# A hybrid SSM and attention block on one Trainium2 core: the order of the last stage, with block states multiplied one block ahead

## The chip, the cores and the metric

The kernel runs on one core of one Trainium2 chip as a single launch. The metric is device microseconds of an execution; the time before is the median of three runs. A profiled execution gives the trace that all rows below come from. Its engines are TensorE (PE; PEld is its weight load), VectorE (DVE), ScalarE (ACT), GpSimd (POOL) and SyncE (SP). Everything is 32-bit floating point.

## The reference

Three layers are computed for one sequence of T = 512 positions and width D = 1024: an attention layer and a gated MLP layer, each with a feed-forward part, and then a hybrid layer. Only the end of the hybrid layer matters here:

```python
attn = nsa_attention(...) * silu(z_a)          # 512 columns, 8 heads
y = s5_mixer(u, ...)                           # 512 columns: 32 groups of 16 channels, 64 complex states each
y = gelu(y)
y = y * sigmoid(y @ glu_w + glu_b)
ssm = y * silu(z_s)
x = x + gate * (concatenate([attn, ssm]) @ w_out)
```

`s5_mixer` is a linear recurrence over time, `s[t] = lam * s[t-1] + b @ u[t]`, `y[t] = real(c @ s[t]) + d * u[t]`, with a complex diagonal `lam` for each group and state.

## The kernel before, in words

Every engine has one instruction stream, written out by hand in the order in which it is to run; engines wait for each other through semaphores that count up (`sem(...)`, `wait_ge`). A product in full precision is three matmuls (`three`, L557) of operands that ScalarE and VectorE split into a high and a low part (`split`, L1246 and L1818).

The recurrence is cut into chunks of L = 8 positions, so NCH = 64 chunks, and the 32 groups into NBLK = 4 blocks of GB = 8 groups. For a block these steps follow each other:

- POOL loads the block's tables: `Gt`, `Er`, `Ei`, `r8` (L536, semaphore `tab_in`), `Hc`, `Hs` (L537) and the Toeplitz matrices `Tz` (L538, both `out_in`). There are two buffers. Block 1 waits for the end of the attention's scores, block b of 2 and 3 for `y_mm` b - 1, the end of `outputs(b - 2)`.
- `states(blk)` (TensorE, L1093): the inputs of each chunk times `Gt`, the state that each chunk adds; 8 products into one PSUM bank, semaphore `x_full`.
- `swap(blk)` (ScalarE, L1702 and L1703): the two halves of that bank, exchanged, into the tile `wst`; it waits for `st_done` of the block before, since `wst` is read until then.
- `recurrence(blk)` (VectorE, L2692 to L2702): rotate, eight scans over the chunks (L2696), and the two products `v_a` and `v_b` (L2701, L2702). The two products overwrite what `outputs(blk - 1)` reads and wait for `y_mm` blk. `v_b` counts `st_done`.
- `outputs(blk)` (TensorE, L1155, L1157, L1159): `UT` times `Tz` plus `v_a` times `Hc` plus `v_b` times `Hs`; it waits for `out_in` and for `st_done` blk + 1, and counts `y_mm`.
- `gelu_y(blk)` (ScalarE, L1759) writes `y_nat` and counts `yn_gelu`; for two blocks at a time `turn_y(pair)` (TensorE, L777) transposes it and `turned_y(pair)` (VectorE, L2794) copies it out. Then `high_y`, `low_y` split it for the gating product (L1212), which is followed by the sigmoid, the mix and the last half of `w_out`.

Between these steps stand eight `attention_part(o)`: the attention's half of `w_out` for one tile of 128 output columns, 12 matmuls each, added to `xT` by VectorE (L2785). Part 4 needs the second slab of weights; the gating weights take the buffer of parts 0 to 3.

The order on TensorE before is: `outputs(0)`, part 0, `states(1)`, parts 1 and 2, `outputs(1)`, `states(2)`, `turn_y(0)`, parts 3 and 4, `outputs(2)`, `states(3)`, parts 5 and 6, `outputs(3)`, part 7, `turn_y(1)`, gating product. Each product takes the next of eight PSUM banks in turn (`bank()`) and waits until as many banks have been freed (`acc_free`, counted by VectorE through `free`) that its own is among them.

`states(0)`, `swap(0)` and the recurrence of block 0 stand inside the loop over the 64 units of the attention before it (`NUH`), at the loop steps STATES_0, SWAP_0 and RECURRENCE_0. In a step s of that loop TensorE transposes the probabilities of unit s - 6 (L1113), ScalarE copies them to `h_pt` (L1730), and TensorE multiplies the units s - 8 and s - 7 by the values (L1124, semaphore `ho_full`). `h_pt` is a ring of three tiles, so that copy u waits for the product that read unit u - 3. The first layer's attention has a ring of four (`a_pt`, L1478). After the loop's products a compressed part (L1083) is added, VectorE gates it (L2768) and ScalarE and VectorE split it into `o_hi` and `o_lo`, which part 0 reads.

Of the kernel before, what the change touches and what calls it, by code (L numbers as in the profile page):

```python
# [8 lines left out]
ACT = mybir.ActivationFunctionType  # L9
AX = mybir.AxisListType  # L10

P = 128
T = 512
# [72 lines left out]
def program(nc, I, out, tab_d, tz_d):  # L86
    ctx = ExitStack()
    with ctx:
# [14 lines left out]
        def at(name, offset, shape, dt=F32):  # L103
            size = 4 * math.prod(shape[1:])
            assert ARENA + offset + size <= nc.sbuf_usable_end, (name, offset, size)
            return nc.alloc_sbuf_tensor_at(name, shape, dt, offset=ARENA + offset)
# [6 lines left out]
        K = 1024  # L113
# [91 lines left out]
        hk = at("hk", 40 * K, [P, 2, T])  # L205
        hv = at("hv", 44 * K, [P, TT, 256])
        h_p = at("h_p", 48 * K, [P, 8, T])
        h_pt = at("h_pt", 64 * K, [P, 3, T])
        h_gate = at("h_gate", 70 * K, [P, T])
        o_hi = at("o_hi", 72 * K, [P, 4, T], F32R)  # L210
        o_lo = at("o_lo", 0, [P, 4, T], F32R)
# [38 lines left out]
        U = at("U", placed[0], [NCH, GB, L * CH])  # L250
        gT = seq("gT", [N_BR * H_HEADS, T])
        hT = seq("hT", [2 * CMP_PAD, 2, 256])
        z_t = seq("z_t", [P, T])
        assert placed[0] <= 109 * K, placed

        placed[0] = 44 * K
# [122 lines left out]
        CMP_STEPS = {step: (n // 2, n % 2) for n, step in enumerate((6, 14, 25, 31, 36, 42, 47, 53))}  # L379
        CMP_SCALE = {step + 4: i for step, (i, part) in CMP_STEPS.items() if part == 0}  # L380
        OUT_STEPS = {16 * i + 22: i for i in range(4)}
        STATES_0, SWAP_0, RECURRENCE_0 = NUH + 1, NUH + 3, NUH + 3
        ZA_STEPS = {16 * i + SIDE_H.starts[1] + 3: i for i in range(4)}
        H_USES = sorted([*SIDE_H.starts, KCT_STEP, *U_STEPS, *CMP_STEPS])
        H_READ = len(SIDE_A.starts) + 1 + H_USES.index(SIDE_H.starts[-1]) + 1
# [156 lines left out]
        def _(pe):  # L542
# [553 lines left out]
            for s in range(NUH + 7):  # L1096
                if s < NUH and s % 2 == 0:
                    i, it, br, _ = UNITS_H[s]
                    n, ts = P * (it + 1), slice(it * P, (it + 1) * P)
                    if s >= 2:  # L1100
                        pe.wait_ge(sem("hs_done"), s - 1)
                    for g in range(H_GROUPS):
                        r = slice(HD * g, HD * g + HD)
                        last = mm(ps[(s + g) % 3][:, 0:n], hqr[r, i, ts], hk[r, br - 1, 0:n], start=True, stop=True)  # L1104
                    last.then_inc(sem("hs_full"), 1)
                u = s - 6
                if 0 <= u < NUH:
                    n = P * (UNITS_H[u][1] + 1)
                    pe.wait_ge(sem("hp_ready"), u + 1)
                    if u >= 2:  # L1110
                        pe.wait_ge(sem("hpt_ready"), u - 1)
                    for j in range(0, n, P):
                        last = nc.tensor.transpose(ps[3 + u % 2][:, j:j + P], h_p[:, u % 8, j:j + P], ident[:])  # L1113
                    last.then_inc(sem("ht_full"), 1)
                u = s - 8
                if u >= 0 and s % 2 == 0:
                    i, it, br, _ = UNITS_H[u]
                    pe.wait_ge(sem("hpt_ready"), u + 2)
                    if u % 16 == 0 and i >= 2:
                        pe.wait_ge(sem("hxo_gated"), i - 1)  # L1120
                    for j in range(it + 1):
                        for g in range(H_GROUPS):
                            vc = slice((br - 1) * P + g * HD, (br - 1) * P + (g + 1) * HD)
                            last = mm(ps[5 + i % 2][HD * g:HD * g + HD, it * P:(it + 1) * P], hv[:, j, vc],  # L1124
                                      h_pt[:, (u + g) % 3, j * P:(j + 1) * P], start=it == 0 and br == 1 and j == 0, stop=False, skip_group_check=True)
                    last.then_inc(sem("ho_full"), 1)
                if s in OUT_STEPS:
                    compressed_out(OUT_STEPS[s])
                if s == STATES_0:
                    pe.wait_ge(sem("hs_done"), NUH)  # L1130
                    states(0)
                side(SIDE_H, s, pair_h)
                if s == KCT_STEP:
                    pe.wait_ge(sem("kcn_done"), 1)
                    pe.wait_ge(sem("side_free"), base[0])
                    base[0] += 1
                    nc.tensor.transpose(ps[7][:, 0:CMP_PAD], kcn[:].rearrange("n g d -> n (g d)"), ident[0:CMP_PAD, 0:CMP_PAD])\
                      .then_inc(sem("kct_full"), 1)
                if s in U_STEPS:
                    turn_u(*U_STEPS[s])  # L1140
                if s in CMP_STEPS:
                    compressed(*CMP_STEPS[s])
# [41 lines left out]
                    transposes([y_nat[pair][:, i, :] for i in range(4 * half, 4 * half + 4)], "yt_full")  # L1184

            outputs(0)
            c.add("bank", 5)
            attention_part(0)
            states(1)
            attention_part(1)  # L1190
            attention_part(2)
            outputs(1)
            states(2)
            turn_y(0)
            attention_part(3)
            attention_part(4)
            outputs(2)
            states(3)
            attention_part(5)
            attention_part(6)  # L1200
            outputs(3)
# [32 lines left out]
        def _(act):  # L1234
# [470 lines left out]
            for s in range(NUH + 10):  # L1705
# [19 lines left out]
                if 0 <= u < NUH:  # L1725
                    n = P * (UNITS_H[u][1] + 1)
                    act.wait_ge(sem("ht_full"), u + 1)
                    if u >= 3:
                        act.wait_ge(sem("ho_full"), (u - 3) // 2 + 1)
                    A(h_pt[:, u % 3, 0:n], ps[3 + u % 2][:, 0:n], ACT.Copy).then_inc(sem("hpt_ready"), 1)  # L1730
                if s < NUH:
                    n = P * (UNITS_H[s][1] + 1)
                    act.wait_ge(sem("hs_done"), s + 1)
# [31 lines left out]

            to(1)
            gelu_y(0)
            to(8)
            swap(1)
            to(11)  # L1770
            gelu_y(1)
            to(12)
            swap(2)
            split()
            high_y(0)
            to(17)
            gelu_y(2)
            to(18)
            swap(3)
            to(21)  # L1780
            gelu_y(3)
            split()
            high_y(1)
            to(25)
            assert first % 8 == 0
            c.add("full", 6)
            c.add("slab", 2)
# [12 lines left out]
        def _(dve):  # L1800
# [882 lines left out]
            V.tensor_reduce(kst[:, 0:2], kcsq[:], AX.X, ALU.add).then_inc(sem("kc_red"), 1)  # L2683
            dve.wait_ge(sem("gts_done"), 1)

            def recurrence(blk):

                t = tables(s5_t[blk % 2])
                dve.wait_ge(sem(f"tab_in{blk % 2}"), 16 * (blk // 2 + 1))
# [5 lines left out]
                freed()  # L2695
                step(*[V.tensor_tensor_scan(wst[:, g, :], t["r8"][:, g:g + 1].to_broadcast([P, NCH]), v_c[:, g, :],  # L2696
                                            0.0, ALU.mult, ALU.add) for g in range(GB)])
                if blk:
                    dve.wait_ge(sem("y_mm"), blk)

                step(tt(v_a[:, :, 1:], wst[:, :, 0:NCH - 1], t["Er"][:, :, 0:NCH - 1], ALU.mult))  # L2701
                tt(v_b[:, :, 1:], wst[:, :, 0:NCH - 1], t["Ei"][:, :, 0:NCH - 1], ALU.mult).then_inc(sem("st_done"), 1)  # L2702

            for s in range(NUH + 11):
# [54 lines left out]
                    step(stt(za[:, i, :], z_t[:], 1.0, za[:, i, :], ALU.add, ALU.mult))  # L2759
                if s == RECURRENCE_0:  # L2760
                    step(V.memset(v_a[:, :, 0:1], 0.0), V.memset(v_b[:, :, 0:1], 0.0))
                    recurrence(0)
                if s - 2 in OUT_STEPS:
                    i = OUT_STEPS[s - 2]
                    dve.wait_ge(sem("c_out"), i + 1)
# [41 lines left out]
                tt(zs[:, ct, :], zs[:, ct, :], yT[:, ct, :], ALU.mult).then_inc(sem("yz_done"), 1)  # L2807

            split()
            y_free(0, 6)  # L2810
            attention_part(0)
            recurrence(1)
            attention_part(1)
            attention_part(2)
            y_free(1)
            recurrence(2)
            turned_y(0)
            split()
            for ct in range(2):
                low_y(ct)  # L2820
                gate_y(ct)
            attention_part(3)
            attention_part(4)
            y_free(2)
            recurrence(3)
            attention_part(5)
            attention_part(6)
            y_free(3)
# [136 lines left out]
```

## Time and profile before

| | |
|---|---|
| median of 3 runs | 1770.91 us (1770.57 to 1771.04) |
| profiled execution, its own time | 1771.28 us |
| its span, first to last instruction | 1769.5 us |
| granted TensorE clock, mean | 0.994 |
| last stage, from the first `outputs` to the gating product | 1685.1 to 1732.2 us |

Times in the rows are microseconds from the start of the span. In a timeline a row has start, duration, engine, line, operation, out<-in and how many instructions were merged; in brackets stands how long the engine was idle before it and who ended that. In the chain that ended last a row is a piece of the one chain of work and waits that leads to the last instruction; "issue" is time for which the profile shows no releaser. The granted clock is a share of 2.4 GHz; half of it is 1.2 GHz.

### The profile page before, as it was taken

The page shows a single profiled execution, that of the slowest core. Times are in us where ns is not written, and L with a number is a line of the kernel's source. Part 1 is how long each engine was busy: PE and PEld are TensorE (multiplying, and loading weights), DVE is VectorE, ACT ScalarE, POOL GpSimd, SP SyncE. Part 2 cuts the span into 40 slices and gives each one's busy share as a digit, 9 for nine tenths or more (in the row PEclk, how much of TensorE's full clock was granted, in tenths as well). Part 3 has the DMA queues.
Part 4 walks back from the last instruction along what each step waited for, and adds up shares of the span by engine and source line. Part 5 has one row for each costly group of instructions (what it writes and reads, how often), then busy time and mean ns, then how long its engine had stood idle before and what let it go on. Part 6 is the DMA issues. An engine that isn't in the chain of part 4 may idle for free.

```text
span 1769.5 us, 24066 instructions
## 1 busy us (share of the span) xinstructions
PE 1711.4 (97%) x9233; PEld 1409.6 (80%) x9233; DVE 1207.2 (68%) x2381; ACT 688.7 (39%) x1100; POOL 122.2 (7%) x230
## 2 busy tenths in 40 slices
PE   4999999999999999999999999999999999999989
PEld 3777769888888898888888889888888887866677
DVE  7778666876467658877566557866476658866675
ACT  4324674523242335663232335322332342366632
POOL 0001102001100100000001001011001100000000
PEclk9999999999999999999999999999999999999999
DMA  9355314435333523335535323445344522410341
GB/s 379 123 178 191 112 48 170 144 119 182 125 120 119 181 72 143 119 143 190 190 111 187 131 95 112 158 128 203 119 143 131 190 72 96 152 39 25 146 177 48
DMA packets 47166, 243.87 MB, mean 138 GB/s; under 512 B 7248, under 2 KB 7408, under 8 KB 28368
## 3 DMA queue, kind: packets, MB, share of 16 engines
q1 hardware_dynamic: 25136, 157.46, 24.8%
q0 software_dynamic: 21920, 84.92, 14.1%
q8 instruction: 73, 1.20, 0.3%
q14 instruction: 37, 0.30, 0.0%
HBM read 229.23 MB, written 13.12 MB: 137 GB/s over the span
## 4 chain that ended last, share of the span: by engine, by line
PE 81%; DVE 12%; ACT 3%; issue 2%; DMA 2%; DVEq 0%; SPq 0%; ACTq 0%
PE ps L557 71%; DVE w_lo L1818 3%; PE ps L983 1%; ACT w_hi L1246 1%; DVE ada_first L2315 1%; PE ps L791 1%; DMA ada_raw<-in_ada 1%; DVE pre L2049 1%; PE ps L1124 1%; PE ps L1113 1%; DVE ada_raw L1956 1%; PE ps L800 1%; PE ps L814 1%; PE ps L1104 1%; DMA xT<-in_xT 0%
## 5 line engine op out<-in xcount | busy, mean ns | idle before, releaser
L557 PE MATMUL ps<-h_hi,w_hi 128*128 128x512 f32 (+1 forms) x1008 | 378.5, 376 | 5.7 <-DVE w_lo L1818 3.1
L1818 DVE TENSOR_TENSOR w_lo<-w_raw,w_hi 128x2048 fp32r<-128x2048 f32 x128 | 293.3, 2291 | 123.1 <-ACT w_hi L1246 122.8
L557 PE MATMUL ps<-h_lo,w_hi 128*128 128x512 f32 (+1 forms) x1008 | 372.8, 370 | 0.0
L1246 ACT ACTIVATE w_hi<-w_raw 128x2048 fp32r<-128x2048 f32 x128 | 244.5, 1910 | 329.3 <-PE ps L557 303.9
L557 PE MATMUL ps<-h_hi,w_lo 128*128 128x512 f32 (+1 forms) x1008 | 372.5, 370 | 0.0
L557 PEld LDWEIGHTS ps<-h_hi,w_hi 128*128 128x128 f32 x1008 | 190.6, 189 | 41.3 <-issue 4.5
L557 PEld LDWEIGHTS ps<-h_hi,w_lo 128*128 128x128 f32 x1008 | 190.5, 189 | 32.1
L557 PEld LDWEIGHTS ps<-h_lo,w_hi 128*128 128x128 f32 x1008 | 190.7, 189 | 30.2
L557 PE MATMUL ps<-hid_hi,w_hi 128*128 128x512 f32 (+1 forms) x576 | 211.3, 367 | 0.0
L557 PE MATMUL ps<-hid_hi,w_lo 128*128 128x512 f32 (+1 forms) x576 | 210.6, 366 | 0.0
L557 PE MATMUL ps<-hid_lo,w_hi 128*128 128x512 f32 (+1 forms) x576 | 210.5, 366 | 0.0
L557 PE MATMUL ps<-w_hi,h_hi 128*128 128x512 f32 (+1 forms) x400 | 155.0, 388 | 16.1 <-DVE h_lo L2335 9.1
L557 PE MATMUL ps<-w_lo,h_hi 128*128 128x512 f32 (+1 forms) x400 | 152.1, 380 | 0.0
L557 PE MATMUL ps<-w_hi,h_lo 128*128 128x512 f32 (+1 forms) x400 | 152.1, 380 | 0.0
L1956 DVE CUSTOM_DVE_ANT_0 ada_raw<-ada_raw,cond 128x1024 f32<-128x1024 f32 x104 | 125.5, 1221 | 16.8 <-DMA ada_raw<-in_ada 15.8
L557 PEld LDWEIGHTS ps<-hid_lo,w_hi 128*128 128x128 f32 x576 | 108.7, 189 | 17.6
L557 PEld LDWEIGHTS ps<-hid_hi,w_hi 128*128 128x128 f32 x576 | 108.6, 189 | 17.6
L557 PEld LDWEIGHTS ps<-hid_hi,w_lo 128*128 128x128 f32 x576 | 108.6, 189 | 17.4
L465 POOL DMA_DIRECT2D ada_raw<-in_ada x104 | 55.5, 534 | 794.9 <-DVE mod_s L1956 789.4
L1543 ACT ACTIVATE relu<-ps 128x512 f32<-128x512 f32 x56 | 33.5, 599 | 191.7 <-PE ps L557 191.4
L1980 DVE SCALAR_TENSOR_TENSOR xT<-ps,mod,xT 128x512 f32<-128x512 f32 x64 | 47.6, 749 | 83.0 <-PE ps L557 82.7
L557 PEld LDWEIGHTS ps<-w_hi,h_hi 128*128 128x128 f32 x400 | 77.2, 193 | 33.4 <-DVE w_lo L1818 8.3
(428 smaller groups left out, 2611.5 us busy)
## 6 DMA issues: line engine op xcount, KB each, us to landing
w_raw<-in_slabs SPq DMA_DIRECT2D x133, 1024.0 KB, 4.8
ada_raw<-in_ada POOLq DMA_DIRECT2D x104, 512.0 KB, 5.1
s_tables<-s_tab POOLq DMA_DIRECT2D x4, 2180.0 KB, 8.3
ada_first<-in_ada SPq DMA_DIRECT2D x16, 512.0 KB, 15.2
st_raw<-in_slabs SPq DMA_DIRECT2D x5, 1024.0 KB, 4.9
s_t<-s_tables POOLq DMA_DIRECT2D x4, 1152.0 KB, 8.5
s_t<-s_tables POOLq DMA_DIRECT2D x4, 1028.0 KB, 6.5
a_bias<-in_a_bias POOLq DMA_DIRECT2D x16, 256.0 KB, 3.3
```

The lines of the kernel that those rows point to most:

```text
L465: gp.dma_start(ada_raw[:, k % 2, :], I["ada"][k]).then_inc(sem(f"ada_in{k % 2}"), 16)
L557: last = mm(o, l, r, start=start and n == 0, stop=stop and n == 2, skip_group_check=resumed)
L791: last = mm(ps[(s + j) % 3][:, 0:n], q, k, start=True, stop=True)
L800: last = nc.tensor.transpose(ps[3 + u % 2][:, j:j + P], a_p[:, u % 8, j:j + P], ident[:])
L814: last = mm(ps[5 + i % 2][HD * par:HD * par + HD, it * P:(it + 1) * P], value(UNITS_A[u + par], j), a_pt[:, (u + par) % 4, j * P:(j + 1) * ...
L983: last = mm(b[:, t * P:(t + 1) * P], b_v[:, t, gm * P:(gm + 1) * P], b_ws[:, gm // 3, :], start=True, stop=True)
L1104: last = mm(ps[(s + g) % 3][:, 0:n], hqr[r, i, ts], hk[r, br - 1, 0:n], start=True, stop=True)
L1246: A(w_hi[s][:], w_raw[:, s, :], ACT.Copy).then_inc(sem("hi_done"), 1)
L1543: A(relu[:, g % 2, :], b[:], ACT.Relu).then_inc(sem("relu_done"), 1)
L1818: tt(w_lo[s][:], w_raw[:, s, :], w_hi[s][:].bitcast(F32), ALU.subtract).then_inc(sem("lo_done"), 1)
L1956: V.tensor_tensor_reduce(out=w, in0=w, in1=cond[:, which, :], scale=1.0, scalar=0.0, op0=ALU.mult, op1=ALU.add, accum_out=mod_s[:, o:o + 1 ...
L1980: free(stt(xT[:, o, :], b[:], mod[:, g + o:g + o + 1], xT[:, o, :], ALU.mult, ALU.add))
```

## The change

The states of block 2 are multiplied in front of `outputs(1)`, those of block 3 in front of `outputs(2)`. VectorE's `recurrence` is cut in two, `scans` and `turned_states`, so that the scans of a block can run before the outputs of the block in front of it are done; ScalarE's swaps and VectorE's other steps follow the new order. The swap of block 0 stands one loop step earlier. `h_pt` becomes a ring of four tiles, and `z_t` moves to another place in SBUF. Five banks that were left out at the start are used, and one (`c.add("bank")`) is left out later.

```diff
@@ -205,7 +205,6 @@
         hk = at("hk", 40 * K, [P, 2, T])
         hv = at("hv", 44 * K, [P, TT, 256])
         h_p = at("h_p", 48 * K, [P, 8, T])
-        h_pt = at("h_pt", 64 * K, [P, 3, T])
         h_gate = at("h_gate", 70 * K, [P, T])
         o_hi = at("o_hi", 72 * K, [P, 4, T], F32R)
         o_lo = at("o_lo", 0, [P, 4, T], F32R)
@@ -250,7 +249,8 @@
         U = at("U", placed[0], [NCH, GB, L * CH])
         gT = seq("gT", [N_BR * H_HEADS, T])
         hT = seq("hT", [2 * CMP_PAD, 2, 256])
-        z_t = seq("z_t", [P, T])
+        h_pt = [at(f"h_pt{n}", (64 + 2 * n) * K, [P, T]) for n in range(3)] + [seq("h_pt3", [P, T])]
+        z_t = at("z_t", 96 * K + 512, [P, T])
         assert placed[0] <= 109 * K, placed
 
         placed[0] = 44 * K
@@ -379,7 +379,7 @@
         CMP_STEPS = {step: (n // 2, n % 2) for n, step in enumerate((6, 14, 25, 31, 36, 42, 47, 53))}
         CMP_SCALE = {step + 4: i for step, (i, part) in CMP_STEPS.items() if part == 0}
         OUT_STEPS = {16 * i + 22: i for i in range(4)}
-        STATES_0, SWAP_0, RECURRENCE_0 = NUH + 1, NUH + 3, NUH + 3
+        STATES_0, SWAP_0, RECURRENCE_0 = NUH + 1, NUH + 2, NUH + 3
         ZA_STEPS = {16 * i + SIDE_H.starts[1] + 3: i for i in range(4)}
         H_USES = sorted([*SIDE_H.starts, KCT_STEP, *U_STEPS, *CMP_STEPS])
         H_READ = len(SIDE_A.starts) + 1 + H_USES.index(SIDE_H.starts[-1]) + 1
@@ -1122,7 +1122,7 @@
                         for g in range(H_GROUPS):
                             vc = slice((br - 1) * P + g * HD, (br - 1) * P + (g + 1) * HD)
                             last = mm(ps[5 + i % 2][HD * g:HD * g + HD, it * P:(it + 1) * P], hv[:, j, vc],
-                                      h_pt[:, (u + g) % 3, j * P:(j + 1) * P], start=it == 0 and br == 1 and j == 0, stop=False, skip_group_check=True)
+                                      h_pt[(u + g) % 4][:, j * P:(j + 1) * P], start=it == 0 and br == 1 and j == 0, stop=False, skip_group_check=True)
                     last.then_inc(sem("ho_full"), 1)
                 if s in OUT_STEPS:
                     compressed_out(OUT_STEPS[s])
@@ -1184,18 +1184,18 @@
                     transposes([y_nat[pair][:, i, :] for i in range(4 * half, 4 * half + 4)], "yt_full")
 
             outputs(0)
-            c.add("bank", 5)
             attention_part(0)
             states(1)
             attention_part(1)
             attention_part(2)
+            c.add("bank")
+            states(2)
             outputs(1)
-            states(2)
-            turn_y(0)
             attention_part(3)
             attention_part(4)
+            turn_y(0)
+            states(3)
             outputs(2)
-            states(3)
             attention_part(5)
             attention_part(6)
             outputs(3)
@@ -1725,9 +1725,9 @@
                 if 0 <= u < NUH:
                     n = P * (UNITS_H[u][1] + 1)
                     act.wait_ge(sem("ht_full"), u + 1)
-                    if u >= 3:
-                        act.wait_ge(sem("ho_full"), (u - 3) // 2 + 1)
-                    A(h_pt[:, u % 3, 0:n], ps[3 + u % 2][:, 0:n], ACT.Copy).then_inc(sem("hpt_ready"), 1)
+                    if u >= 4:
+                        act.wait_ge(sem("ho_full"), (u - 4) // 2 + 1)
+                    A(h_pt[u % 4][:, 0:n], ps[3 + u % 2][:, 0:n], ACT.Copy).then_inc(sem("hpt_ready"), 1)
                 if s < NUH:
                     n = P * (UNITS_H[s][1] + 1)
                     act.wait_ge(sem("hs_done"), s + 1)
@@ -1765,23 +1765,23 @@
 
             to(1)
             gelu_y(0)
+            to(3)
+            swap(1)
+            to(7)
+            swap(2)
             to(8)
-            swap(1)
-            to(11)
             gelu_y(1)
-            to(12)
-            swap(2)
             split()
+            to(13)
+            swap(3)
             high_y(0)
+            to(14)
+            gelu_y(2)
             to(17)
-            gelu_y(2)
-            to(18)
-            swap(3)
-            to(21)
             gelu_y(3)
             split()
             high_y(1)
-            to(25)
+            to(21)
             assert first % 8 == 0
             c.add("full", 6)
             c.add("slab", 2)
@@ -2683,7 +2683,7 @@
             V.tensor_reduce(kst[:, 0:2], kcsq[:], AX.X, ALU.add).then_inc(sem("kc_red"), 1)
             dve.wait_ge(sem("gts_done"), 1)
 
-            def recurrence(blk):
+            def scans(blk):
 
                 t = tables(s5_t[blk % 2])
                 dve.wait_ge(sem(f"tab_in{blk % 2}"), 16 * (blk // 2 + 1))
@@ -2695,9 +2695,12 @@
                 freed()
                 step(*[V.tensor_tensor_scan(wst[:, g, :], t["r8"][:, g:g + 1].to_broadcast([P, NCH]), v_c[:, g, :],
                                             0.0, ALU.mult, ALU.add) for g in range(GB)])
+
+            def turned_states(blk):
+
+                t = tables(s5_t[blk % 2])
                 if blk:
                     dve.wait_ge(sem("y_mm"), blk)
-
                 step(tt(v_a[:, :, 1:], wst[:, :, 0:NCH - 1], t["Er"][:, :, 0:NCH - 1], ALU.mult))
                 tt(v_b[:, :, 1:], wst[:, :, 0:NCH - 1], t["Ei"][:, :, 0:NCH - 1], ALU.mult).then_inc(sem("st_done"), 1)
 
@@ -2759,7 +2762,8 @@
                     step(stt(za[:, i, :], z_t[:], 1.0, za[:, i, :], ALU.add, ALU.mult))
                 if s == RECURRENCE_0:
                     step(V.memset(v_a[:, :, 0:1], 0.0), V.memset(v_b[:, :, 0:1], 0.0))
-                    recurrence(0)
+                    scans(0)
+                    turned_states(0)
                 if s - 2 in OUT_STEPS:
                     i = OUT_STEPS[s - 2]
                     dve.wait_ge(sem("c_out"), i + 1)
@@ -2807,22 +2811,27 @@
                 tt(zs[:, ct, :], zs[:, ct, :], yT[:, ct, :], ALU.mult).then_inc(sem("yz_done"), 1)
 
             split()
-            y_free(0, 6)
+            y_free(0)
             attention_part(0)
-            recurrence(1)
+            scans(1)
+            turned_states(1)
             attention_part(1)
             attention_part(2)
+            free(V.engine_nop())
+            c.add("bank")
+            scans(2)
             y_free(1)
-            recurrence(2)
+            turned_states(2)
+            attention_part(3)
+            attention_part(4)
             turned_y(0)
+            scans(3)
+            y_free(2)
+            turned_states(3)
             split()
             for ct in range(2):
                 low_y(ct)
                 gate_y(ct)
-            attention_part(3)
-            attention_part(4)
-            y_free(2)
-            recurrence(3)
             attention_part(5)
             attention_part(6)
             y_free(3)
```

## Rows read from the trace of the kernel before

**Rows 1.** The page, engines: busy time, share of the span, instructions.

```profile
PE 1711.4 (97%) x9233; PEld 1409.6 (80%) x9233; DVE 1207.2 (68%) x2381; ACT 688.7 (39%) x1100; POOL 122.2 (7%) x230
```

**Rows 2.** The chain that ended last, 1684 to 1736: start us, us, what.

```profile
1684.14 0.69 DVE v_b L2702
...
1685.08 0.44 PE ps L1155 x4
...
1689.43 3.05 PE ps L557 x12
1692.48 1.73 PE ps L1093 x16
...
1699.76 0.96 issue
1700.72 0.44 PE ps L1155 x4
...
1703.56 1.93 PE ps L1093 x16
1705.49 0.88 PE ps L777 x8
1706.37 5.48 PE ps L557 x24
1711.85 0.49 issue
...
1722.64 2.88 issue
...
1728.36 2.97 PE ps L557 x12
...
1732.21 4.19 PE ps L557 x19
```

**Rows 3.** Timeline of VectorE, blocks 1 and 3: start us, us, instruction [idle before].

```profile
1695.56 0.69 DVE L2692 TENSOR_TENSOR v_c<-ps,s_t 128x512 f32<-128x512 f32 x1 [2.29 <-ACT wst L1703]
...
1699.93 0.68 DVE L2702 TENSOR_TENSOR v_b<-wst,s_t 128x504 f32<-128x504 f32 x1
...
1724.74 0.68 DVE L2702 TENSOR_TENSOR v_b<-wst,s_t 128x504 f32<-128x504 f32 x1
```

**Rows 4.** Busy time by windows of 2 us; the column after POOL is TensorE's granted clock.

```profile
1686.00:1688.00 2.00, 2.00 (x26) 2.00 (x24) 1.88 (x2) 1.97 (x3) 0.00 (x0) 0.55 0.03 8
1688.00:1690.00 2.00, 2.00 (x16) 1.62 (x13) 1.01 (x1) 1.98 (x2) 0.27 (x1) 0.60 0.00 0
```

**Rows 5.** Timeline at the end of the attention: ScalarE, VectorE, TensorE.

```profile
1676.42 0.60 ACT L1730 ACTIVATE h_pt<-ps 128x512 f32<-128x512 f32 x1 [1.68 <-PE ps L1113]
1677.81 0.60 ACT L1730 ACTIVATE h_pt<-ps 128x512 f32<-128x512 f32 x1 [0.80 <-PE ps L1113]
1678.43 0.59 ACT L1702 ACTIVATE wst<-ps 64x512 f32<-64x512 f32 x1
...
1679.77 0.69 DVE L2692 TENSOR_TENSOR v_c<-ps,s_t 128x512 f32<-128x512 f32 x1 [4.86 <-ACT wst L1703]
...
1680.83 1.09 PE L1124 MATMUL ps<-h_pt,hv 128*64 128x128 f32 x16 [0.69 <-ACT h_pt L1730]
...
1685.08 0.44 PE L1155 MATMUL ps<-Tz,UT 128*64 128x128 f32 x4 [2.07 <-DVE v_b L2702]
```

**Rows 6.** Block 3's issue on POOL; landings, issues of 1671.5 and 1703.5.

```profile
1703.86 0.53 POOL L536 DMA_DIRECT2D s_t<-s_tables  x1 [12.56 <-PE ps L1159]
...
s_t<-s_tables POOLq DMA_DIRECT2D x1, 1028.0 KB, 7.7
...
s_t<-s_tables POOLq DMA_DIRECT2D x1, 1028.0 KB, 5.3
```

**Rows 7.** Groups by line and shape, ScalarE: count, busy us, mean ns, idle before.

```profile
L1478 ACT ACTIVATE a_pt<-ps 128x512 f32<-128x512 f32 x16 | 9.5, 596 | 6.4 <-PE ps L800 6.2
...
L1730 ACT ACTIVATE h_pt<-ps 128x512 f32<-128x512 f32 x16 | 9.5, 596 | 7.7 <-PE ps L1113 7.7
```

## The prediction

> **What bounds the kernel now.** I read the page first: TensorE is busy for 1711.4 us, 97% of the span [rows 1]. The engine table therefore leaves little to take, and only a stage with holes in it can give time back. The chain that ended last, read over the stage that the diff edits, shows them [rows 2]. From the first `outputs` at 1685.08 to the gating product at 1732.21 the chain is TensorE alone, apart from three pieces of "issue": 0.96, 0.49 and 2.88 us, each right in front of an `outputs` (L1155); in front of the first `outputs` it runs over VectorE instead (the recurrence of block 0). What is "issue" there? The VectorE timeline tells: the last product of a recurrence (`v_b`, L2702) ends at 1699.93 + 0.68 = 1700.61 and at 1725.42 [rows 3], and TensorE starts 0.11 and 0.10 us later, at 1700.72 and 1725.52. All three holes, and the one ahead of the first `outputs`, are a wait for `st_done`. The reader should see the cause in the order: `states` of a block is multiplied *behind* the `outputs` of the block before, and only two attention parts (5.48 us, 24 products) cover swap and recurrence, whose VectorE part alone is 1700.61 - 1695.56 = 5.05 us [rows 3].
>
> The fourth loss is the clock. `outputs(0)` takes 1689.43 - 1685.08 = 4.35 us, `outputs(1)` the same work in 1703.56 - 1700.72 = 2.84 us [rows 2]; the granted clock is 0.55 and 0.60 of full in 1686 to 1690 [rows 4], so about half of it passed at 1.2 instead of 2.4 GHz. Ahead of it TensorE had stood still for 2.07 us in front of that `outputs` and for 0.69 us just before [rows 5].
>
> **The change, part by part.**
>
> *SWAP_0 one step earlier.* ScalarE copies the states of block 0 between `h_pt` 60 and 61 instead of behind 61. `h_pt` 60 ends at 1676.42 + 0.60 = 1677.02; VectorE now starts 1679.77 - 1678.43 = 1.34 us after the first copy does (two copies of 0.59 and the way to VectorE), so it will start at about 1677.04 + 1.34 = 1678.38 in place of 1679.77 [rows 5]: 1.39 us earlier, and `v_b` ends at 1684.83 - 1.39 = 1683.44 [rows 2]. What is queued behind the swap on ScalarE is `h_pt` 61: 1678.27 instead of 1677.81, 0.46 us late, and TensorE's last attention products, which wait for `h_pt`, move by as much. They and the compressed part end at 1685.08 - 2.07 = 1683.01 now [rows 5] and at about 1683.45 then, level with `v_b`. So `outputs(0)` starts near 1683.7, a gain of **1.4 us** (with the reaction of 0.25 us that it has now; bounds 0.9, if the delay of 0.46 comes on top, and 1.6, with the reaction of 0.11 of the other three).
>
> *Clock.* The hole ahead of `outputs(0)` shrinks to about 0.25 us. I take the low stretch as gone: 4.35 - 2.84 = 1.51, and 0.3 of the first attention part (3.05 against 5.48 / 2 = 2.74) [rows 2], **1.8 us**. Bounds: 0 (it stays, or comes at another place of the stage) and 1.8. I take the upper end, since what stood before the fall is nearly all removed.
>
> *`states(2)` ahead of `outputs(1)`.* It adds nothing to TensorE (16 matmul records, 1.73 us behind wide products, 1.93 behind `outputs`) but stands as cover in front of the wait. `states(1)` ends at S; swap and recurrence end 1.34 + 5.05 = 6.4 us later [rows 3, 5]; TensorE has two parts and `states(2)`, 5.48 + 1.73 = 7.21 us of work, until `outputs(1)` [rows 2]. The wait of **0.96 us** goes, with 0.8 us to spare.
>
> *`scans(2)` before `y_free(1)`, `turned_states(2)` behind.* Blocks 2 and 3 now have whole stages as cover: from the end of `states(2)` to `outputs(2)` lie `outputs(1)` 2.84, two parts 5.48, the turn 0.88 and `states(3)` 1.93, 11.1 us, against 6.4 of swap, scans and products (a spare of 4.7, less the two attention additions that stand ahead of the scans on VectorE). `states(3)` to `outputs(3)`: 2.84 + 5.48 = 8.3 us against 6.4. So **0.49 and 2.88 us** go; the second has 1.9 us to spare. No VectorE instruction is added beyond an empty one that frees a bank; all are moved.
>
> *POOL's queue.* It still loads blocks 2 and 3 after `y_mm` 1 and 2, but `states(3)` now follows `outputs(1)` after two parts and a turn, 5.48 + 0.88 = 6.36 us. The issue stood 1703.86 - 1703.56 = 0.30 us behind the end of `outputs(1)`, and the load of block 3 landed 5.3 us later; one that shared the queues with another block's load took 7.7 [rows 6]. 0.30 + 5.3 = 5.6: 0.76 us to spare; 0.30 + 7.7 = 8.0: a wait of 1.6. In the new order no other large load is in flight at that moment (the weights of the last product follow splits at other times), so I take the nearer row and **0**, bounds 0 and 1.6. The Trainium skill (DMA: Bandwidth & Descriptors, Anatomy of one DMA) fits such a load as 2.0 us plus bytes over 436 GB/s, an estimated 4.4 us for these 1028 KB, which would leave 1.7 us to spare, and by it rival A would fall away. The landings of 5.3 and 7.7 us are both longer than that and decide here.
>
> *Splits, banks, `turn_y(0)`, ScalarE's new order.* The gating weights are split by VectorE behind `turned_states(3)`, under the two parts ahead of `outputs(3)`; the bank counts ask only for work that ends microseconds before. Cost 0; the cover is those products, and if it were too thin, the split would be late for the gating product.
>
> *Fourth probability tile.* No cost, no gain. Copy u waits for its transpose, and TensorE issues that behind the products that freed tile u - 3, so the dropped wait never ended last. A ring of three tiles (L1730) and the first attention's ring of four (L1478) show 596 ns for the same copy, and both wait for transposes alone [rows 7].
>
> **Sum.** 1.4 + 1.8 + 0.96 + 0.49 + 2.88 = 7.5 us. Behind the gating product everything keeps its distance to the last turn, so the end moves by as much. The profiled execution took 1771.28 us (span 1769.5); less 7.5 is 1763.8. The median, 1770.91, lies 0.37 lower: **1763.4 us**.
>
> **The rivals.**
>
> *A. The tables of block 3 come late.* For it: a spare of 0.76 us is small beside landings that differ by 2.4 us. Against: the slow ones overlapped other loads. The whole chain behind `states(3)` moves by 1.6: 1765.0. Chance 0.17.
>
> *B. The low clock stays or moves.* For it: after a hole of 2.88 us the fourth `outputs` took 1728.36 - 1725.52 = 2.84 us, full speed [rows 2], so the length of a hole alone doesn't decide, and the new order still has holes of about 0.7 us before the last attention products. Against: the large hole is gone. 1.8 us are not gained: 1765.2. Chance 0.15. With A as well: 1766.8, chance 0.03.
>
> *C. The cause of the wait is another.* If `outputs` waited for its own tables (`out_in`) and not for `st_done`, 0.96 + 0.49 + 2.88 = 4.3 us would stay: 1767.7. Against it: 0.11 and 0.10 us behind `v_b`. Chance 0.07.
>
> *D. Slower.* TensorE now goes from short groups to short groups (outputs, states, turns) without a rest, and if it fell to half clock again and again in them, each stretch like that of 1686 to 1690 would cost 1.8 us. The forecast counts none, so n of them end at 1763.4 + 1.8 n: the change loses from five on (1772.4), and with seven it ends at 1776.0. Against: the same groups from 1700 to 1732 now run at full clock throughout. The Trainium skill (TensorE: Matmul & The Clock Gate, A second HAM failure mode) describes a kernel whose TensorE pauses shortly between groups of matmuls and swings between the two levels. The trace has one such fall in this stage and none in the groups of `outputs(1)` to `outputs(3)`. Chance 0.04.
>
> **How the numbers follow.** Forecast 0.54, A 0.17, B 0.15, A and B 0.03, C 0.07, D 0.04. The low end adds what the bounds leave to 7.5: 0.2 at the first start, 0.2 if `states(3)` takes 1.73, and 0.34 by which the fastest run (1770.57) lies below the median, together 0.74, with 0.2 more for overlaps that the timeline rounds away: 1762.4. The high end takes in A with B, 1766.8. About 0.2% (3.5 us) is what a measurement of this kernel can tell from no change; forecast, A, B and both are beyond it (4.1 or more): 0.89 faster; C (3.2) is within it: 0.07; D is slower: 0.04.
>
> **What would show it.** Right: no "issue" piece before any L1155 in the chain; `outputs(0)` begins near 1683.7 and takes about 2.85 us at granted clock 1.0; the gating product begins near 1724.6. Each step wrong: a wait on TensorE at L1093 for the load of block 3 (A), a stretch at half clock between 1680 and 1725 (B, D), a hole before L1155 that ends without a `v_b` just ahead of it (C), `h_pt` copies other than 596 ns for the widest (the fourth tile).

## The result, and the profile after

| | before | after |
|---|---|---|
| median | 1770.57 us (5 runs, 1769.37 to 1771.04) | 1761.81 us (5 runs, 1758.62 to 1763.58) |
| profiled execution / its span | 1771.28 / 1769.5 us | 1758.62 / 1756.8 us |
| mean granted clock | 0.994 | 0.998 |

The ratio is 0.9948, 95% interval 0.9938 to 0.9959: 8.8 us faster in the medians. The forecast of faster was right; the time lies 1.6 us under the forecast of 1763.4 and 0.6 us under the range.

The chain that ended last, of the kernel after, over the edited stage (start us, us, what), answers to [rows 2]:

```profile
1678.35 0.22 issue
1678.57 0.44 PE ps L1155 x4
...
1681.41 2.99 PE ps L557 x12
1684.40 1.73 PE ps L1093 x16
1686.13 5.54 PE ps L557 x24
1691.67 1.73 PE ps L1093 x16
1693.40 0.37 PE ps L1155 x4
...
1702.72 1.73 PE ps L1093 x16
1704.46 0.37 PE ps L1155 x4
...
1712.90 0.37 PE ps L1155 x4
...
1719.49 4.25 PE ps L557 x19
```

The three "issue" pieces of 0.96, 0.49 and 2.88 us are gone: each L1155 follows straight on L1093 or L557. `outputs(0)` takes 1681.41 - 1678.57 = 2.84 us. From its start to the gating product it is 40.92 us, before 1732.21 - 1685.08 = 47.13 [rows 2].

The timeline of the kernel after at the end of the attention (TensorE, ScalarE, VectorE; then POOL's load for block 3), to be read against [rows 5] and [rows 6]:

```profile
1668.92 1.90 PE L1093 MATMUL ps<-UT,s_t 128*128 128x64 f32 x16
...
1671.30 0.60 ACT L1730 ACTIVATE h_pt<-ps 128x512 f32<-128x512 f32 x1 [1.69 <-PE ps L1113]
1671.92 0.59 ACT L1702 ACTIVATE wst<-ps 64x512 f32<-64x512 f32 x1
...
1673.15 1.09 ACT L1730 ACTIVATE h_pt<-ps 128x512 f32<-128x512 f32 x2
...
1673.26 0.69 DVE L2692 TENSOR_TENSOR v_c<-ps,s_t 128x512 f32<-128x512 f32 x1 [3.46 <-ACT wst L1703]
...
1678.57 0.44 PE L1155 MATMUL ps<-Tz,UT 128*64 128x128 f32 x4 [0.22 <-DVE v_b L2705]
...
1691.85 0.68 DVE L2705 TENSOR_TENSOR v_b<-wst,s_t 128x504 f32<-128x504 f32 x1
...
1696.48 0.53 POOL L536 DMA_DIRECT2D s_t<-s_tables  x1 [13.20 <-PE ps L1159]
```

The landing of that last load (KB, us from issue to landing):

```profile
s_t<-s_tables POOLq DMA_DIRECT2D x1, 1028.0 KB, 5.3
```

Here everything stands about 5 us earlier than before *already ahead of the change*: the copy of `h_pt` 60 starts at 1671.30 instead of 1676.42 [rows 5], 5.12 us. Relative to it the stage behaves as forecast: VectorE starts 1.96 us after that copy (3.35 before), `outputs(0)` 7.27 us after it (8.66 before). The rest of the span is 85.5 us against 93.1, 7.6 less, and the sum had said 7.5. With the 5.12 us added, `outputs(0)` begins at 1683.69 and the gating product at 1724.61, where 1683.7 and 1724.6 were forecast. That the two agree so closely is in part luck: the profiled execution before had one stretch at half clock in this stage, the one that the sum counts, and another execution of the same kernel had two (before_again, below).

Where do the 5.12 us come from? Windows of the two kernels (us, busy time of PE, PEld, DVE, ACT, POOL, then granted clock, DMA share, GB/s). The kernel before:

```profile
672.00:676.00 4.00, 4.00 (x13) 3.22 (x12) 0.00 (x0) 0.00 (x0) 0.00 (x0) 0.57 0.91 315
1082.00:1086.00 4.00, 4.00 (x21) 4.00 (x22) 0.33 (x1) 0.00 (x0) 0.08 (x1) 0.57 0.93 337
1444.00:1448.00 4.00, 4.00 (x14) 3.15 (x13) 0.00 (x0) 0.00 (x0) 0.00 (x0) 0.59 0.79 262
```

The kernel after, in the same parts of the work:

```profile
670.00:676.00 6.00, 5.08 (x24) 4.26 (x25) 2.50 (x6) 1.29 (x4) 0.00 (x0) 1.00 0.65 233
1080.00:1086.00 6.00, 5.95 (x50) 5.95 (x51) 3.85 (x11) 2.44 (x6) 0.18 (x1) 1.00 0.90 347
1440.00:1448.00 8.00, 8.00 (x37) 6.66 (x38) 4.57 (x12) 2.96 (x7) 0.00 (x0) 1.00 0.38 131
```

The execution before had three stretches at 1.2 GHz ahead of the stage, this one none: 5.12 / 3 = 1.7 us each. Was that the change, or chance?

### The profile page after: what moved, and what is told of

Read it like the earlier page. It is cut to its first block, busy times and chain, and to the rows that moved or that the text cites. A ratio compares the mean times of both kernels' runs of the same rounds, so it can differ in the third digit from the quotient of the medians.

```text
span 1756.8 us, 24065 instructions
## 1 busy us (share of the span) xinstructions
PE 1704.5 (97%) x9233; PEld 1403.9 (80%) x9233; DVE 1207.6 (69%) x2381; ACT 688.9 (39%) x1100; POOL 122.3 (7%) x230
## 4 chain that ended last, share of the span: by engine, by line
PE 82%; DVE 11%; ACT 3%; issue 2%; DMA 2%; DVEq 0%; SPq 0%; ACTq 0%
PE ps L557 72%; DVE w_lo L1818 3%; PE ps L983 1%; ACT w_hi L1246 1%; PE ps L1124 1%; PE ps L791 1%; DVE pre L2049 1%; PE ps L1113 1%; DMA ada_raw<-in_ada 1%; DVE ada_raw L1956 1%; PE ps L800 1%; PE ps L814 1%; PE ps L1104 1%; DVE ada_first L2315 1%; DMA xT<-in_xT 0%
## 5 line engine op out<-in xcount | busy, mean ns | idle before, releaser
L557 PE MATMUL ps<-h_hi,w_hi 128*128 128x512 f32 (+1 forms) x1008 | 378.1, 375 | 5.7 <-DVE w_lo L1818 3.0
L557 PE MATMUL ps<-h_lo,w_hi 128*128 128x512 f32 (+1 forms) x1008 | 372.4, 369 | 0.0
L557 PE MATMUL ps<-h_hi,w_lo 128*128 128x512 f32 (+1 forms) x1008 | 372.0, 369 | 0.0
L557 PEld LDWEIGHTS ps<-h_hi,w_hi 128*128 128x128 f32 x1008 | 190.0, 189 | 41.2 <-issue 4.5
L557 PEld LDWEIGHTS ps<-h_hi,w_lo 128*128 128x128 f32 x1008 | 190.0, 188 | 32.3
L557 PEld LDWEIGHTS ps<-h_lo,w_hi 128*128 128x128 f32 x1008 | 190.1, 189 | 30.1
L557 PE MATMUL ps<-hid_hi,w_hi 128*128 128x512 f32 (+1 forms) x576 | 211.4, 367 | 0.0
L557 PE MATMUL ps<-hid_hi,w_lo 128*128 128x512 f32 (+1 forms) x576 | 210.6, 366 | 0.0
L557 PE MATMUL ps<-hid_lo,w_hi 128*128 128x512 f32 (+1 forms) x576 | 210.6, 366 | 0.0
L557 PE MATMUL ps<-w_hi,h_hi 128*128 128x512 f32 (+1 forms) x400 | 153.9, 385 | 16.0 <-DVE h_lo L2335 10.0
L557 PE MATMUL ps<-w_lo,h_hi 128*128 128x512 f32 (+1 forms) x400 | 150.8, 377 | 0.0
L557 PE MATMUL ps<-w_hi,h_lo 128*128 128x512 f32 (+1 forms) x400 | 150.5, 376 | 0.0
L557 PEld LDWEIGHTS ps<-hid_hi,w_hi 128*128 128x128 f32 x576 | 108.6, 189 | 17.6
L557 PEld LDWEIGHTS ps<-hid_lo,w_hi 128*128 128x128 f32 x576 | 108.7, 189 | 17.4
L557 PEld LDWEIGHTS ps<-hid_hi,w_lo 128*128 128x128 f32 x576 | 108.6, 189 | 17.5
L557 PEld LDWEIGHTS ps<-w_hi,h_hi 128*128 128x128 f32 x400 | 76.3, 191 | 33.2 <-DVE w_lo L1818 8.2
```

What stands on the lines that cost most here:

```text
L557: last = mm(o, l, r, start=start and n == 0, stop=stop and n == 2, skip_group_check=resumed)
```

## The experiments

In all of them "stage" is the span less the start of the first product of `states(0)`, and a "low stretch" is one at half clock. (The clock also reads low in the last 2 us of some spans, behind TensorE's last product, where nothing waits for it; that is not counted.) Of before that product stands in TensorE's timeline as

```profile
1674.04 1.90 PE L1093 MATMUL ps<-UT,s_t 128*128 128x64 f32 x16
```

which makes 1769.5 - 1674.04 = 95.46 us; after it is 1756.8 - 1668.92 = 87.88 us. The profiles, with the times of all runs:

| kernel | stage, us | low stretches in it | `outputs(0)` / `outputs(3)`, us | median (range) of the runs, us | ratio to before, 95% interval |
|---|---|---|---|---|---|
| before | 95.46 | 1 | 4.35 / 2.85 | | |
| before_again | 97.15 | 2 | 4.52 / 4.51 | 1770.08 (1766.40 to 1771.62) | 1.000, 0.9991 to 1.0009 |
| swap_only | 94.13 | 1 | 2.85 / 4.51 | 1766.93 (1766.19 to 1769.85) | 0.9987, 0.9978 to 0.9996 |
| order_only | 89.27 | 0 | 2.84 / 2.85 | 1763.75 (1762.79 to 1765.60) | 0.9967, 0.9955 to 0.9979 |
| after_again | 87.96 | 0 | 2.84 / 2.84 | 1761.26 (1759.61 to 1764.10) | 0.9955, 0.9941 to 0.9968 |
| after_third | 87.89 | 0 | 2.84 / 2.85 | 1762.59 (1760.92 to 1763.91) | 0.9960, 0.9946 to 0.9973 |
| fill_holes | 93.70 | 0 | 2.84 / 2.84 | 1767.82 (1764.62 to 1769.12) | 0.9986, 0.9977 to 0.9995 |
| fill_first | 95.44 | 1 | 2.84 / 4.50 | 1769.44 (1768.01 to 1771.76) | 0.9998, 0.9989 to 1.0007 |
| fill_last | 93.66 | 0 | 2.84 / 2.84 | 1767.70 (1766.18 to 1770.96) | 0.9989, 0.9980 to 0.9998 |
| tile_only | 95.49 | 1 | 2.84 / 4.51 | 1769.78 (1768.03 to 1772.38) | 0.9999, 0.9990 to 1.0008 |
| swap_first | 87.22 | 0 | 2.84 / 2.84 | 1760.77 (1759.06 to 1764.09) | 0.9949, 0.9936 to 0.9962 |
| swap_first_again | 87.14 | 0 | 2.84 / 2.84 | 1761.28 (1759.53 to 1764.02) | 0.9949, 0.9936 to 0.9963 |
| tables_last | 100.36 | 2, long | 2.84 / 2.85 | 1774.31 (1767.09 to 1776.51) | 1.0016, 1.0006 to 1.0027 |

The kernel before, run beside them, had medians of 1769.70, 1769.88 and 1770.03 us on the three chips (22, 29 and 21 runs, 1767.74 to 1772.52).

**before_again** and **after_again**: no edit.

> The kernel before, unchanged, once more. Theory (the change gives 7.5 us in its own stage; the 5.1 us that the profiled execution after gained ahead of it are three half-clock stretches which an execution has or has not, whatever the kernel): ratio 1.000, executions that differ by whole stretches of about 1.7 us, and a profile in which the stage from the first product of states(0) to the end of the span takes 95.5 us, wherever the stretches ahead of it lie. Rival (the change itself removed those three stretches): this kernel has them in every execution, all within 2 us of 1770.5.

> The changed kernel, once more. Theory: the stage from the first product of states(0) to the end takes 87.9 us again, and the executions differ by whole stretches of 1.7 us, between about 1758.5 and 1764. Rival (the change removes the stretches ahead of its stage): all executions near 1758.6.

The unchanged kernel has low stretches elsewhere this time. Windows of before_again over its stage:

```profile
1684.00:1688.00 4.00, 4.00 (x44) 3.83 (x40) 2.89 (x2) 3.95 (x4) 0.00 (x0) 0.58 0.01 4
1724.00:1728.00 4.00, 4.00 (x46) 4.00 (x48) 1.21 (x2) 0.00 (x0) 0.00 (x0) 0.61 0.00 0
```

`outputs(0)` has its stretch, and `outputs(3)`, behind the hole of 2.88 us, has one too, which the first profile had not; the stage is 97.15 - 95.46 = 1.69 us longer. Ahead of the stage this execution has two (near 312 and 674 us), the changed kernel in after_again two (672, 1444), in after_third two (312, 674). So the stretches ahead come and go in both kernels: the rival that the change removed them falls. My own expectation of 95.5 us for the stage of before was too simple; the two profiles have one stretch and two.

**swap_only**:

```diff
-        STATES_0, SWAP_0, RECURRENCE_0 = NUH + 1, NUH + 3, NUH + 3
+        STATES_0, SWAP_0, RECURRENCE_0 = NUH + 1, NUH + 2, NUH + 3
```

> The kernel before with SWAP_0 one step earlier and nothing else. Theory: outputs(0) starts 1.4 us earlier against states(0), the hole ahead of it shrinks from 2.07 to about 0.25 us and the half-clock stretch in outputs(0) goes: stage 95.5 - 1.4 - 1.8 = 92.3 us, time 3.2 us less than before. Rival (the hole does not cause the low clock): stage 94.1 us, outputs(0) again 4.35 us.

The chain that ended last of swap_only (the pieces of waiting only):

```profile
1680.01 0.22 issue
...
1693.30 0.96 issue
...
1705.39 0.51 issue
...
1716.21 2.86 issue
```

`outputs(0)` starts 9.65 us after `states(0)` instead of 11.04: 1.39 us earlier, as forecast, at full clock. The other three waits stand as they were, and behind the longest a low stretch now sits in `outputs(3)` (4.51 us), which makes the stage 94.13 us. That is the number of the rival (94.1), but not for its reason: `outputs(0)` takes 2.85 us and not 4.35. One profile can't tell whether the hole brought the stretch; fill_holes below can. The median is 2.8 us below the kernel before, 3.2 were expected. Its windows:

```profile
1680.00:1684.00 4.00, 3.78 (x53) 3.49 (x53) 3.26 (x3) 3.20 (x3) 0.64 (x2) 1.00 0.01 4
1719.00:1723.00 4.00, 3.93 (x42) 3.96 (x44) 1.29 (x2) 0.00 (x0) 0.00 (x0) 0.57 0.00 0
```

**order_only**: the changed kernel with `SWAP_0` at `NUH + 3` and the ring of three tiles.

> The new order of states, outputs and scans, without the earlier swap and without the fourth tile. Theory: the waits of 0.96, 0.49 and 2.88 us ahead of outputs(1) to outputs(3) go, the first hole of 2.07 us and the half-clock stretch in outputs(0) stay: stage 95.5 - 4.3 = 91.2 us, time 4.3 us less. Rival (the low clock goes with the order): 89.4 us.

TensorE's timeline and one window of order_only:

```profile
1685.57 0.44 PE L1155 MATMUL ps<-Tz,UT 128*64 128x128 f32 x4 [2.07 <-DVE v_b L2705]
```

```profile
1685.00:1689.00 4.00, 3.43 (x51) 3.20 (x52) 3.30 (x4) 3.02 (x3) 0.29 (x1) 1.00 0.02 4
```

The hole of 2.07 us is there again, in front of the same `outputs(0)`, and this time the clock does not fall, though my theory had expected that it would; the stage comes out near the rival's 89.4 us. But the order is not what kept the clock up: tile_only and fill_last have the old order and a hole of 2.07 and 1.96 us, and `outputs(0)` takes 2.84 us in both. The stage, 89.27 us, is 1.39 longer than that of the changed kernel, which is the swap's share. The median is 5.95 us below the kernel before, where 4.3 were expected. Without low stretches the stage of before is 95.46 - 1.69 = 93.77, so the order is worth 93.77 - 89.27 = 4.50 us; the waits alone were 4.33.

**fill_holes, fill_first, fill_last**: the kernel before, with products put in front of the wait for `v_b`. They end before it and write only what `outputs` overwrites.

```diff
-                pe.wait_ge(sem("st_done"), blk + 1)
                 b = bank()
+                for g in range((8, 0, 0, 12)[blk]):
+                    mm(b[:, g % GB * NCH:(g % GB + 1) * NCH], t["Gt"][:, g % GB, :], UT[:, blk * GB + g % GB, :], start=True, stop=True)
+                pe.wait_ge(sem("st_done"), blk + 1)
```

fill_first has `(8, 0, 0, 0)`, fill_last `(0, 0, 0, 12)`.

> The kernel before, with products like those of states (8 of them, 1.73 us) put in front of outputs(0)'s wait and 12 (2.6 us) in front of outputs(3)'s; outputs overwrites them. Nothing else moves, so the waits end when they did and TensorE only works where it stood still. Theory (the holes of 2.07 and 2.88 us are where the half-clock stretches of this stage come from, in most executions and not in all): no stretch in the stage, which takes 93.8 us in every execution, and a median 2 to 3 us below the kernel before, without a wait removed. Rival (the low clock has nothing to do with the holes): median as before, stage 95.5 or 97.2 us in the profile.

> The kernel before with the 8 products in front of outputs(0)'s wait alone. Theory: each hole brings a half-clock stretch in a part of the executions; by the earlier runs the first hole costs about 1.3 us on average: median about 1.3 us below the kernel before, outputs(0) in 2.84 us, the hole of 2.88 us still followed by a stretch in most executions. Rival (only the later hole counts): as before.

> The kernel before with the 12 products in front of outputs(3)'s wait alone. Theory: the second hole costs about 1.3 us on average: median about 1.3 us below the kernel before, outputs(3) in 2.84 us. Rival (only the first hole counts, as the profiled execution alone would say): as before.

TensorE's timeline of fill_holes (the added products are L1151, `outputs` begins at L1157):

```profile
1682.41 1.90 PE L1151 MATMUL ps<-UT,s_t 128*128 128x64 f32 x16
1684.45 0.44 PE L1157 MATMUL ps<-Tz,UT 128*64 128x128 f32 x4
...
1720.32 2.79 PE L1151 MATMUL ps<-UT,s_t 128*128 128x64 f32 x24
1723.28 0.44 PE L1157 MATMUL ps<-Tz,UT 128*64 128x128 f32 x4 [0.17 <-DVE v_b L2704]
```

More work, no wait removed, and 2.1 us less (1769.88 - 1767.82): the holes do bring the low clock, and the rival falls. The filling itself takes nothing off that shows: the stage is 93.70 us, that of before without low stretches 93.77. fill_last alone gives 2.3 us (1770.03 - 1767.70, interval 0.4 to 3.5), fill_first 0.6 (interval from 1.9 less to 1.2 more: not told from nothing); I had expected 1.3 for each. So the hole in front of `outputs(3)` seems to cost more than the one in front of `outputs(0)`, but the two intervals overlap, and this is not shown. TensorE's timeline of fill_first shows the clock falling inside it (0.42 becomes 0.70):

```profile
1721.83 0.44 PE L1157 MATMUL ps<-Tz,UT 128*64 128x128 f32 x4 [2.89 <-DVE v_b L2704]
...
1722.77 0.70 PE L1159 MATMUL ps<-s_t,v_a 128*64 128x128 f32 x4
```

**tile_only**: the kernel before with the new `h_pt` and `z_t` alone.

> The kernel before with the fourth tile for turned probabilities and the new place of z_t, and nothing else. Theory (the dropped wait never ended last): ratio 1.000, the attention loop and the stage unchanged (93.8 us and 1.7 for each half-clock stretch in it), widest copy 596 ns. Rival (the tile carries a part of the 8.5 us): 1 us or more faster.

Ratio 0.9999. ScalarE's group of the widest copy in tile_only (count, busy us, mean ns, idle before), 595 ns against 596 [rows 7]:

```profile
L1730 ACT ACTIVATE h_pt<-ps 128x512 f32<-128x512 f32 x16 | 9.4, 595 | 7.7 <-PE ps L1113 7.7
```

**tables_last**: the changed kernel, with the load of `tab_d[b][:, TAB_OUT:]` (`tab_in`, which `states` waits for) moved behind the two `out_in` loads.

> The changed kernel with the table that states needs as the last of POOL's three loads of a block instead of the first. It measures the margin of rival A: the three loads were down 9.75 us after outputs(1) ended, and TensorE reaches states(3) 6.4 us after it, states(2) 10.5 us after outputs(0), whose loads took 12.6. Theory (the load's 5.3 us are hidden with 0.8 us to spare, and every us beyond is paid): waits of about 3.3 us in front of states(3) and 2.2 us in front of states(2), stage 93.4 us. Rival (other work hides it): stage 87.9 us.

TensorE's timeline and the clock's windows of tables_last:

```profile
1699.18 3.06 PE L1093 MATMUL ps<-UT,s_t 128*128 128x64 f32 x16 [2.05 <-DMA s_t<-s_tables]
...
1717.27 3.67 PE L1093 MATMUL ps<-UT,s_t 128*128 128x64 f32 x16 [3.50 <-DMA s_t<-s_tables]
```

```profile
1700.00:1707.00 7.00, 7.00 (x59) 6.85 (x58) 3.34 (x11) 1.18 (x2) 0.00 (x0) 0.52 0.02 4
1716.00:1723.00 7.00, 5.73 (x36) 5.62 (x38) 0.71 (x2) 1.97 (x4) 0.00 (x0) 0.57 0.02 9
```

The waits are what was expected, 2.05 + 3.50 = 5.55 us. But the stage took 100.36 us and not the 93.4 that I expected. That is 100.36 - 87.90 = 12.5 us more than in the changed kernel and 6.9 us more than the waits, because each is followed by some 7 us at half clock. The fastest run took 1767.09 us, the slowest, which is the profiled one, 1776.51; the fastest seems to have been spared most of that, which no trace shows.

**swap_first**: the changed kernel with `SWAP_0` at `NUH + 1`, run twice, the second time beside the changed kernel (after_third).

> The changed kernel with the swap of block 0 another step earlier, between h_pt 59 and 60, where ScalarE stood idle for 1.69 us. Theory: the swap starts when states(0) ends; h_pt 60 ends 0.6 us later, but h_pt 61 0.6 us earlier, since no swap stands between them; outputs(0) starts about 9.0 instead of 9.65 us after states(0), stage 87.2 us, time 0.6 us less than the changed kernel (which took 1761.3 and 1761.8 us). Rival (the later h_pt 60 is what counts): stage 88.5 us.

> The changed kernel with the swap another step earlier, beside the changed kernel on the same chip: stage 87.2 us, median about 0.7 us below it if the stretches ahead of the stage are as many; rival: no difference that shows among executions that differ by 1.7 us steps.

> The changed kernel beside the next one, on the same chip: stage 87.9 us, median 1761 to 1762 us.

Timeline of swap_first, ScalarE and TensorE:

```profile
1673.71 0.59 ACT L1702 ACTIVATE wst<-ps 64x512 f32<-64x512 f32 x1 [1.24 <-PE ps L1093]
...
1674.94 1.20 ACT L1730 ACTIVATE h_pt<-ps 128x512 f32<-128x512 f32 x2
1676.35 0.60 ACT L1730 ACTIVATE h_pt<-ps 128x512 f32<-128x512 f32 x1 [0.20 <-PE ps L1113]
...
1680.72 0.44 PE L1155 MATMUL ps<-Tz,UT 128*64 128x128 f32 x4
```

`h_pt` 60 and 61 follow each other with no swap between, and `outputs(0)` starts 1680.72 - 1671.78 = 8.94 us after `states(0)`, without a hole. The stage is 0.7 us shorter than that of the changed kernel, in both profiles; the medians, 1761.28 beside 1762.59 on one chip, point the same way, but executions that differ by up to 4.5 us don't settle 0.7 with five runs (1762.59 itself lies above the 1761 to 1762 that I expected of the changed kernel). By the stage it is the best version here.

## Why the prediction was right and where it was wrong

*The waits* (0.96, 0.49, 2.88 us): right, by their cause too. All three are gone as soon as the order changes (order_only) and stay when it does not (swap_only). In fill_first the trace also names `v_b` as what ended the longest of them (2.89 us, above). Rival C is out.

*SWAP_0*: right, 1.39 us in swap_only and in the changed kernel, with `h_pt` 61 late by as much as worked out: it starts 1673.15 - 1671.30 = 1.85 us behind `h_pt` 60, before 1.39 [rows 5], 0.46 us more.

*POOL's queue*: right. The load of block 3 landed 5.3 us after its issue once more, at 1696.48 + 5.3 = 1701.78, and TensorE came to `states(3)` at 1702.72: 0.9 us to spare (0.76 forecast). tables_last shows that the spare is real, and that past it a microsecond of waiting costs more than one. The Trainium skill (DMA: Bandwidth & Descriptors, Anatomy of one DMA) gives an estimated 4.4 us for this load; the trace says 5.3, with no other block's load ahead of it.

*Splits, banks, ScalarE's new order*: right, no cost shows. The stage of before without low stretches, less the waits and the swap, is 93.77 - 4.33 - 1.39 = 88.05 us; the changed kernel takes 87.88 to 87.96.

*Fourth tile*: right, nothing that shows (tile_only; its stage less one low stretch is 95.49 - 1.69 = 93.80 us).

*Rivals A, B and D*: none came. No profile of the changed kernel (three of three) shows a wait at L1093 or a low stretch in the stage, its short groups included. A TensorE that swings between the two levels because of short pauses between groups, as the Trainium skill describes it (TensorE: Matmul & The Clock Gate, A second HAM failure mode), is seen in no run of this stage: the falls here are single ones, each behind a wait of 2.05 to 3.50 us.

*Clock*: this step failed in its mechanism, and its size came out near the mark by luck. It stands in "1.8 us. Bounds: 0 (it stays, or comes at another place of the stage) and 1.8". I read one execution and took its one low stretch, in `outputs(0)`, for the whole term. The traces show that a hole is followed by a low stretch in some executions and not in others: the hole of about 2 us was followed by one in two of the five profiles that have it (before and before_again, not order_only, tile_only and fill_last), the hole of 2.9 us in four of five (before_again, swap_only, tile_only and fill_first, not before). I even noted the second hole, and used its full clock as an argument for rival B instead of as a second possible stretch. So the upper bound had to be two stretches, 3.4 us, and on average the holes cost 2.1 us (fill_holes, interval 0.9 to 4.1), a part of it in front of `outputs(3)`, where I counted nothing (fill_last, interval 0.4 to 3.5). A term of 1.8 us for the hole of `outputs(0)` alone is not borne out: filling that hole gave 0.6 us (interval from 1.9 less to 1.2 more).

*The range*: this is where the number failed, by the same mistake, in the start of 1770.91 us and in the low end's "0.34 by which the fastest run (1770.57) lies below the median". Low stretches also fall ahead of the stage: besides one near 45 us that all fourteen profiles have, three in five of them, two in six, one in two and none in one, whichever kernel it was. At 1.7 us each, executions of one kernel differ by several us: 1766.40 to 1772.52 for the kernel before, 1758.62 to 1764.10 for the one after. Over 72 runs on three chips the kernel before has medians of 1769.7 to 1770.0, about 1 us below the three runs that I subtracted from. 5.7 us of waits and swap and 2.1 of clock from 1769.9 make 1762.1 us; medians of 1761.26, 1761.81 and 1762.59 were measured. So of the 1.6 us by which the time lies under the forecast, 1.0 is the start and 0.3 the clock; the 0.3 that are left are less than these medians of five runs differ among themselves (1.33).

## What to carry to other kernels

Where a product waits for a chain on other engines, put the next independent product in front of the wait, and start the chain one stage ahead. The thinnest cover here, in front of `outputs(1)`, had 0.87 us to spare (`v_b` ends at 1692.53, TensorE arrives at 1693.40), and that was enough. Where the order can't be changed, products that are overwritten, put into the waits, took back 2.1 us (fill_holes). Count a hole in TensorE's work not by its length alone but with the clock that may fall behind it, and count every such hole, not the one that fell in the execution at hand. Before subtracting a few microseconds from a median of three, look at how many low stretches the profiled execution has.

## What the runs showed of the hardware

A fall of the clock is not fixed to a place in the program: the same instructions at 672 or 1444 us of the kernel ran at 0.57 and 0.59 of full clock in one execution and at 1.00 in another, and a hole of 2.07 us did and did not bring one. What stands ahead of those instructions is the same in both executions: products with one column each (L677, L678) for some 1 us, then a wait of 1.03 us. TensorE's timeline of before, where the clock falls (the fourth product behind the wait takes 0.63 us):

```profile
1441.93 0.36 PE L678 MATMUL ps<-ones,sq 128*128 128x1 f32 x2
1443.33 0.50 PE L557 MATMUL ps<-w_hi,h_hi 128*128 128x512 f32 x1 [1.03 <-DVE w_lo L1818]
...
1444.34 0.63 PE L557 MATMUL ps<-w_hi,h_hi 128*128 128x512 f32 x1
```

and of after, where it does not (the same product takes 0.40 us):

```profile
1438.52 0.36 PE L678 MATMUL ps<-ones,sq 128*128 128x1 f32 x2
1439.91 0.50 PE L557 MATMUL ps<-w_hi,h_hi 128*128 128x512 f32 x1 [1.03 <-DVE w_lo L1818]
...
1440.71 0.40 PE L557 MATMUL ps<-w_hi,h_hi 128*128 128x512 f32 x1
```

So the clock fell behind a wait of 1.03 us in one execution and stayed up behind one of 2.88 us in another (`outputs(3)` of before, 2.85 us). A low stretch of some 4 us cost 1.7 us. After waits of 2.05 and 3.50 us (tables_last) it was longer, some 7 us, and cost 3.4 us for each. What decides whether a hole is followed by one was not tried and stays open; its length alone does not.
